# Feed-forward parts that read their inputs backwards, in another order, or from shifted places

## The edit

Each feed-forward part gets a way of its own to walk its inputs. The parts of layer 0 and of the first of the last two layers are read backwards (columns 255 to 0, the accumulator likewise); ffn_in1 takes the three products in the order hi x hi, lo x hi, hi x lo; ffn_out1 reads the even 64-byte lines (16 columns each) and then the odd ones; ffn_in2 and ffn_in3 have their inputs 32 and 128 bytes further on, ffn_out2 and ffn_out3 16 and 8 bytes, mlp_in1 32 bytes further on, and mlp_out1 64 bytes earlier (at 0 instead of 16 elements). The producers write to the new places. The lines that only pass these places on are left out below.

```diff
@@ -40,7 +40,7 @@
 ROPE_THETA, RET_BASE = 500000.0, 10000.0
 BIG = 1e30
 TILES2 = ((0, 128), (128, 128), (256, 16))
-S2_STRIDE, MLP_AT, ARENA_PLACE = 320, 16, 832
+S2_STRIDE, ARENA_PLACE = 320, 832
...
 GATES = GATE_F + A_HEADS
+
+
+TURNED_INPUTS = ("ffn_in0", "ffn_out0", "mlp_in0", "mlp_out0")
+ALTERNATE_LINES = ("ffn_out1",)
+WEIGHTS_FIRST = ("ffn_in1",)
+XN_AT = (48, 48, 56, 80)
+HIDDEN_AT = (0, 0, 4, 2)
+MLP_AT = (16, 0)
 
...
-        xn_hi = {S1: chunks(xn_parts, 48, DC, S1), S2: chunks(xn_parts, 0, DC, S2_STRIDE)[:, :, 0:S2]}
-        xn_lo = {S1: chunks(xn_parts, 48 + DC * S1, DC, S1),
-                 S2: chunks(xn_parts, DC * S2_STRIDE, DC, S2_STRIDE)[:, :, 0:S2]}
+        def xn_places(number):
+            return [48, XN_AT[number // 2]][number % 2] if number < 2 * DEPTH else 8 * (number == 2 * DEPTH + 3)
+
+        def xn_hi(number):
+            if number < 2 * DEPTH:
+                return chunks(xn_parts, xn_places(number), DC, S1)
+            return chunks(xn_parts, xn_places(number), DC, S2_STRIDE)[:, :, 0:S2]
+
+        def xn_lo(number):
+            if number < 2 * DEPTH:
+                return chunks(xn_parts, xn_places(number) + DC * S1, DC, S1)
+            return chunks(xn_parts, xn_places(number) + DC * S2_STRIDE, DC, S2_STRIDE)[:, :, 0:S2]
+
...
-        hid_hi, hid_lo = chunks(arena_r, 0, FFN, S1), chunks(arena_r, FFN * S1, FFN, S1)
-        mlp_hi, mlp_lo = (chunks(arena_r, MLP_AT + n * MLP * S2_STRIDE, MLP, S2_STRIDE)[:, :, 0:S2] for n in range(2))
+        hid_hi = [chunks(arena_r, at, FFN, S1) for at in HIDDEN_AT]
+        hid_lo = [chunks(arena_r, at + FFN * S1, FFN, S1) for at in HIDDEN_AT]
+        mlp_hi = [chunks(arena_r, at, MLP, S2_STRIDE)[:, :, 0:S2] for at in MLP_AT]
+        mlp_lo = [chunks(arena_r, at + MLP * S2_STRIDE, MLP, S2_STRIDE)[:, :, 0:S2] for at in MLP_AT]
...
-            def product(acc, hi, lo, src, first, last):
+            def product(acc, hi, lo, src, first, last, name=""):
 
 
                 src_hi, src_lo = src
+                if name in TURNED_INPUTS:
+                    acc, src_hi, src_lo = acc[:, ::-1], src_hi[:, ::-1], src_lo[:, ::-1]
+                if name in ALTERNATE_LINES:
+                    acc, src_hi, src_lo = (v.rearrange("p (a b c) -> p b a c", b=2, c=16) for v in (acc, src_hi, src_lo))
                 nc.tensor.matmul(acc, hi, src_hi, start=first, stop=False)
+                if name in WEIGHTS_FIRST:
+                    nc.tensor.matmul(acc, lo, src_hi, start=False, stop=False)
+                    return nc.tensor.matmul(acc, hi, src_lo, start=False, stop=last)
                 nc.tensor.matmul(acc, hi, src_lo, start=False, stop=False)
                 return nc.tensor.matmul(acc, lo, src_hi, start=False, stop=last)
 
...
                     last = product(acc, w_hi[sub % phase.subs][:, k % SUB, :], w_lo[sub % phase.subs][:, k % SUB, :], src(kk),
-                                   kk == 0, kk == phase.upo * phase.tiles - 1)
+                                   kk == 0, kk == phase.upo * phase.tiles - 1, phase.name)
...
-                return (lambda k: (xn_hi[n][:, k, :], xn_lo[n][:, k, :])), (lambda k: (x_split, DC * number + k + 1))
+                return (lambda k: (xn_hi(number)[:, k, :], xn_lo(number)[:, k, :])), (lambda k: (x_split, DC * number + k + 1))
```

More of the change, by code:

```diff
@@ L597, in first_units @@
                         last = product(acc(u), w_hi[c % phase.subs][:, u, :], w_lo[c % phase.subs][:, u, :], src(c),
-                                       c == 0, c == DC - 1)
+                                       c == 0, c == DC - 1, phase.name)
                     last.then_inc(sub_multiplied, 1)
@@ L1269, in _ @@
                 gated_pairs(ph[f"ffn_in{layer}"], layer, src, ready)
-                src, ready = hidden(hid_hi, hid_lo, f"ffn_in{layer}")
+                src, ready = hidden(hid_hi[layer], hid_lo[layer], f"ffn_in{layer}")
                 dense_outputs(ph[f"ffn_out{layer}"], src, S1, ready)
@@ L1286, in _ @@
                 post_sum(17 + 2 * layer, S2)
-                src, ready = hidden(mlp_hi, mlp_lo, f"mlp_in{layer}")
+                src, ready = hidden(mlp_hi[layer], mlp_lo[layer], f"mlp_in{layer}")
                 dense_outputs(ph[f"mlp_out{layer}"], src, S2, ready)
@@ L1467, in rounded @@
                         weight, col = scaled_by
-                        nc.scalar.activation(xn_hi[S2][:, :, :][:, bass.ds(i * per + o, 1), :].rearrange("p c t -> p (c t)"),
+                        nc.scalar.activation(xn_hi(2 * DEPTH + 3 * (k == 19))[:, :, :][:, bass.ds(i * per + o, 1), :].rearrange("p c t -> p (c t)"),
                                              h[:, i * per + o, :], ACT.Copy,
@@ L1511, in round_normed @@
                     act.wait_ge(xt_ready, c + 1)
-                    nc.scalar.activation(xn_hi[n][:, c, :], xt[:, c % 4, 0:n], ACT.Copy).then_inc(xh_ready, 1)
+                    nc.scalar.activation(xn_hi(number)[:, c, :], xt[:, c % 4, 0:n], ACT.Copy).then_inc(xh_ready, 1)
             def split_residual(k, phase, residues=False):
@@ L1522, in chunk @@
                         act.wait_ge(x_ready, first - DC + c + 1)
-                    hi, value = xn_hi[S1][:, c, :], x[:, c, :]
+                    hi, value = xn_hi((k + 1) // 2)[:, c, :], x[:, c, :]
                     if residues:
@@ L1577, in rounded @@
                     act.wait_ge(pair_done, i * 2 + (FREE_PAIRS + phase.pair0 + q + 1))
-                    nc.scalar.activation(hid_hi[:, i * 2 + q, :], ffn_part[:, slot, :], ACT.Copy).then_inc(part_hi, 1)
+                    nc.scalar.activation(hid_hi[layer][:, i * 2 + q, :], ffn_part[:, slot, :], ACT.Copy).then_inc(part_hi, 1)
                 def turn(i, after=None):
@@ L2189, in rest @@
                     dve.wait_ge(xh_ready, DC * number + c + 1)
-                    nc.vector.tensor_tensor(xn_lo[n][:, c, :], xt[:, c % 4, 0:n], xn_hi[n][:, c, :].bitcast(F32), ALU.subtract)\
+                    nc.vector.tensor_tensor(xn_lo(number)[:, c, :], xt[:, c % 4, 0:n], xn_hi(number)[:, c, :].bitcast(F32), ALU.subtract)\
                         .then_inc(x_split, 1)
@@ L2296, in rest @@
                     dve.wait_ge(xh_ready, DC * number + c + 1)
-                    lo, value, hi = xn_lo[S1][:, c, :], x[:, c, :], xn_hi[S1][:, c, :].bitcast(F32)
+                    lo, value, hi = xn_lo(number)[:, c, :], x[:, c, :], xn_hi(number)[:, c, :].bitcast(F32)
                     if residues:
@@ L2373, in rest @@
                     dve.wait_ge(xh_ready, i * per + (DC * number + o + 1))
-                    stt(xn_lo[S2][:, bass.ds(m, 1), :].rearrange("p c t -> p (c t)"), h[:, m, :],
+                    stt(xn_lo(number)[:, bass.ds(m, 1), :].rearrange("p c t -> p (c t)"), h[:, m, :],
                         param(weight, col, DC)[:, bass.ds(m, 1)],
-                        xn_hi[S2][:, bass.ds(m, 1), :].rearrange("p c t -> p (c t)").bitcast(F32), ALU.mult, ALU.subtract)\
+                        xn_hi(number)[:, bass.ds(m, 1), :].rearrange("p c t -> p (c t)").bitcast(F32), ALU.mult, ALU.subtract)\
                         .then_inc(x_split, 1)
@@ L2397, in rest @@
                     dve.wait_ge(xh_ready, DC * number + c + 1)
-                    stt(xn_lo[S2][:, c, :], h[:, c, :], param("norm_mlp", DC + c), xn_hi[S2][:, c, :].bitcast(F32),
+                    stt(xn_lo(number)[:, c, :], h[:, c, :], param("norm_mlp", DC + c), xn_hi(number)[:, c, :].bitcast(F32),
                         ALU.mult, ALU.subtract).then_inc(x_split, 1)
@@ L2477, in rest @@
                     dve.wait_ge(part_hi, i * 2 + (FFN * layer + q + 1))
-                    nc.vector.tensor_tensor(hid_lo[:, m, :], ffn_part[:, slot, :], hid_hi[:, m, :].bitcast(F32), ALU.subtract)\
+                    nc.vector.tensor_tensor(hid_lo[layer][:, m, :], ffn_part[:, slot, :], hid_hi[layer][:, m, :].bitcast(F32), ALU.subtract)\
                         .then_inc(part_lo, 1)
@@ L2531, in unit @@
                     m = i * phase.body + u
-                    split_hidden(mlp_hi[:, m, :], mlp_lo[:, m, :], part[:, u % 2, :], i * phase.body, u, first)
+                    split_hidden(mlp_hi[int(phase.name[-1])][:, m, :], mlp_lo[int(phase.name[-1])][:, m, :], part[:, u % 2, :], i * phase.body, u, first)
                 stream(phase, unit)
```

## The program it belongs to

```python
def _swiglu(h, w_in, w_out):
    a = h @ w_in
    return (jax.nn.silu(a[..., :FFN_HIDDEN]) * a[..., FFN_HIDDEN:]) @ w_out
...
        x = x + _rmsnorm(m, norm_w[i, 1])
        f = _swiglu(_rmsnorm(x, norm_w[i, 2]), ffn_w_in[i], ffn_w_out[i])
        x = x + _rmsnorm(f, norm_w[i, 3])
```

## The kernel as it stood

| | before |
|---|---|
| median of 3 executions | 2423.37 us (2418.41 to 2433.07) |
| profiled execution, from its first to its last instruction | 2427.9 us |
| TensorE (PE) busy | 2388.4 us, 98% |
| weight loads (PEld) busy | 2293.9 us, 94% |
| VectorE, ScalarE busy | 1705.2 us, 1360.3 us |
| HBM read | 383.07 MB, 158 GB/s over the span |

### One profiled run, no edit

How to read it: one execution, slowest core, us unless ns; L and a number is a source line. 1 busy time by engine, 2 the same in 40 slices (tenths; PEclk the granted TensorE clock), 3 DMA queues, 4 the chain that set the end, 5 groups by cost and what they waited for, 6 DMA issues and landing times.

```text
span 2427.9 us, 55624 instructions
## 1 busy us (share of the span) xinstructions
PE 2388.4 (98%) x20004; PEld 2293.9 (94%) x20004; DVE 1705.2 (70%) x3359; ACT 1360.3 (56%) x2806; POOL 3.4 (0%) x9
## 2 busy tenths in 40 slices
PE   8999999999999999999999999999999999999998
PEld 8899999889999999999998999999899999999998
DVE  7667667877658777776576667657566775677764
ACT  5556555375555545565555555557755444566443
POOL 0000000000000000000000000000000000000000
PEclk9999999999999999999999999999999999999999
DMA  7535564336654444456555456644444555434564
GB/s 238 178 123 166 182 199 157 106 105 182 197 172 133 138 130 138 140 165 194 195 157 174 128 165 187 203 161 155 139 123 143 168 174 175 129 111 140 175 179 130
DMA packets 103400, 385.75 MB, mean 159 GB/s; under 512 B 11344, under 2 KB 13520, under 8 KB 103024
## 3 DMA queue, kind: packets, MB, share of 16 engines
q1 hardware_dynamic: 102784, 381.78, 50.5%
q0 software_dynamic: 496, 2.38, 0.3%
HBM read 383.07 MB, written 1.05 MB: 158 GB/s over the span
## 4 chain that ended last, share of the span: by engine, by line
PE 90%; DVE 6%; ACT 2%; issue 1%; DMA 0%; DVEq 0%; ACTq 0%; SPq 0%
PE acc L526 26%; PE acc L527 25%; PE acc L528 25%; DVE weights_lo L2155 2%; PE acc L732 1%; PE acc L733 1%; PE acc L734 1%; PE acc L754 1%; ACT weights_hi L1313 1%; PE acc L821 1%; PE acc L844 1%; PE acc L866 1%; DVE y L2293 1%; DVE h L2304 1%; PE acc L667 1%
## 5 line engine op out<-in xcount | busy, mean ns | idle before, releaser
L2155 DVE TENSOR_TENSOR weights_lo<-weights,weights_hi 128x512 fp32r<-128x512 f32 (+1 forms) x1392 | 907.0, 682 | 413.1 <-ACT weights_hi L1313 408.8
L526 PE MATMUL acc<-xn_parts,weights_hi 128*128 128x256 f32 (+1 forms) x3456 | 988.8, 286 | 14.3 <-DVE xn_parts L2300 6.8
L527 PE MATMUL acc<-xn_parts,weights_hi 128*128 128x256 f32 (+1 forms) x3456 | 974.7, 282 | 0.0
L528 PE MATMUL acc<-xn_parts,weights_lo 128*128 128x256 f32 (+1 forms) x3456 | 974.4, 282 | 0.0
L1313 ACT ACTIVATE weights_hi<-weights 128x512 fp32r<-128x512 f32 (+1 forms) x1392 | 815.6, 620 | 260.7 <-PE acc L528 230.8
L526 PEld LDWEIGHTS acc<-xn_parts,weights_hi 128*128 128x128 f32 x3456 | 653.7, 189 | 30.7 <-issue 21.8
L528 PEld LDWEIGHTS acc<-xn_parts,weights_lo 128*128 128x128 f32 x3456 | 652.3, 189 | 0.0
L527 PEld LDWEIGHTS acc<-xn_parts,weights_hi 128*128 128x128 f32 x3456 | 650.9, 188 | 0.9
L526 PE MATMUL acc<-arena_r,weights_hi 128*128 128x256 f32 (+1 forms) x1792 | 510.0, 285 | 3.6 <-DVE arena_r L2796 1.2
L528 PE MATMUL acc<-arena_r,weights_lo 128*128 128x256 f32 (+1 forms) x1792 | 506.3, 283 | 0.0
L527 PE MATMUL acc<-arena_r,weights_hi 128*128 128x256 f32 (+1 forms) x1792 | 506.2, 282 | 0.0
(11 more groups left out here) (325 smaller groups left out, 2324.5 us busy)
## 6 DMA issues: line engine op xcount, KB each, us to landing
weights<-in_ffn_in SPq DMA_DIRECT2D x176, 512.0 KB, 3.8
weights<-in_ffn_out SPq DMA_DIRECT2D x64, 704.0 KB, 4.1
weights<-in_att_in SPq DMA_DIRECT2D x72, 512.0 KB, 3.5
weights<-in_mlp_in SPq DMA_DIRECT2D x64, 512.0 KB, 3.5
weights<-in_mlp_out SPq DMA_DIRECT2D x64, 512.0 KB, 3.5
weights<-in_ret_qk SPq DMA_DIRECT2D x32, 512.0 KB, 3.7
weights<-in_ret_v SPq DMA_DIRECT2D x32, 512.0 KB, 3.6
weights<-in_ret_g SPq DMA_DIRECT2D x32, 512.0 KB, 3.6
```

Of the source, the lines that this page charges most:

```text
L526: nc.tensor.matmul(acc, hi, src_hi, start=first, stop=False)
L527: nc.tensor.matmul(acc, hi, src_lo, start=False, stop=False)
L528: return nc.tensor.matmul(acc, lo, src_hi, start=False, stop=last)
L2155: nc.vector.tensor_tensor(w_lo[sub % phase.subs][:, 0:n, :], raw[slot][:, j * SUB:j * SUB + n, :], w_hi[sub % phase.subs][:, 0:n, :].bitca ...
```

## Expected

The prediction took TensorE to bound the kernel, by number of products times their distance. Possible gains of 9.5 and 19 us against a 19 us loss, parts of each, were put at a net 4 us less: 2419 us, range 2398 to 2455.

## Measured

The kernel now needs 0.73% more time.

The kernel became slower, by under one per cent: 2438.18 us (2434.47 to 2440.49, four runs) against 2423.82 us (2418.41 to 2433.07, four runs), a ratio of 1.0073 with a 95% interval of 1.0053 to 1.0094. The profiled execution after the change spans 2438.7 us, the one before 2427.9 us.

A forecast was written before the change was run, and what follows sets the result against it.

The forecast's parts named there:

- What bounds the kernel: Whole kernel: TensorE, busy 2388.4 us; time is the number of products times their distance, and only that distance can move.
- Two paces of the plain code, picked by something other than the address: Feed-forward parts: two paces some 4.5 ns apart, such as 117.1 and 112.6 ns for the same code and addresses.
- I expect parts of each: a net of some 4 us less: Whole kernel: gains and losses from parts changing pace both come in part, net some 4 us less, thus 2419 us.
- The loss side: ffn_in2, ffn_in3 and the four ffn_out: falling to the slower pace would cost 4224 x 4.5 ns = 19 us.
- The gain of 9.5 us: ffn_in0 and ffn_in1: reaching the faster pace would save 2112 x 4.5 ns = 9.5 us.
- The mlp parts: 3072 products of 272 columns: at the faster pace about 119.6 ns instead of 125.9, which could give 19 us.
- Backwards at twice the time: 3120 turned products: broken streaming of operand or accumulator doubles their time, about 365 us more, 2785 us.

## Review

### Why the prediction was wrong

It forecast 2419 us, about 4 us less than before, with a range of 2398 to 2455 us. The time lies inside that range, but it moved 14.4 us the other way, from 2423.82 to 2438.18 us.

**The main cause.** TensorE's distance between products is set by how a product's moving operand is read beside the weight tiles, and nearly every new way of reading is slower than the plain one at its best. Between the two traces the ffn parts (the ffn_in and ffn_out of each layer, with 256 columns) took 12.1 us more, the mlp parts 2.4 us less and all the rest 1.1 us more, together the 10.8 us by which the span grew. Read in the plain way, forwards and at the old place, such a part runs at 113.3 ns or at 117.8. Backwards it ran at 117.8 ns in six of six parts, in alternate lines at 121.3 in three of three, shifted by 32 bytes at 118.3, by 16 at 116.7 or 119.2, by 8 at 120.0, by 128 at 117.8; only the other order of the three products stayed at 113.3. With these ways of reading put into other layers the kernel took 21.8 us more than before on the same chip (2440.40 against 2418.65 us), and each pace went along. With the operand alone walked another way the paces were the same, with the accumulator alone the plain ones stayed. With the operand shifted by 64 bytes three parts ran at 120.0 ns; with operand and weights both moved by 64 bytes four ran at 117.8, and with the weights alone moved four ran at 118.7.

**What bounds the kernel: right.** The forecast took the time as the number of products times their distance, with nothing else moving. After the change VectorE and ScalarE are as busy as before, the clock is full, TensorE's busy time rose by 11.0 us and the span by 10.8.

**Two paces of the plain code, picked by something other than the address: right.** The same kernel traced again ran all eight ffn parts at 113.3 ns, four of which had been at 117.8 ns. The forecast's 4.5 ns between them is what start times give (117.8 - 113.3). These are 272 and nearly 283 cycles of the 2.4 GHz that a granted clock of 1.00 stands for. The Trainium skill, "TensorE: Matmul & The Clock Gate", section "Back-to-back issue gap", gives 262 cycles for an isolated product of 256 columns, and no part here came below 272.

**The step that failed: "I expect parts of each: a net of some 4 us less".** It took a new way of reading to be a new draw between the two paces, with gains and losses about even. It is not such a draw: most ways brought a pace of their own, which came again in other layers. Of the eight ffn parts seven came to 117.8 to 121.3 ns, some on paces that the profile of before doesn't show at all. The loss side had been priced at 19 us, for ffn_in2, ffn_in3 and the four ffn_out; they gave 4.67 + 3.76 + 2.19 + 4.06 + 0.56 + 0.99 = 16.2 us. That this is near 19 is in part luck: ffn_out2 and ffn_out3 were at 117.8 ns before already, so they could not fall to the slower pace, and falls between the two paces alone would have given 3168 x 4.5 ns = 14.3 us; ffn_out1, at 121.3 ns, lost more than the forecast allowed. The gain of 9.5 us, for ffn_in0 and ffn_in1, came to 4.1 us: ffn_in0, read backwards, stayed at 117.8 ns. And that gain, in ffn_in1, belongs to the pace which this part happened to have in that one trace of before, for the plain ffn_in1 ran as fast, 122.01 us, in two later traces.

**The mlp parts: the right side, far too large.** Up to 19 us less were set down for 3072 products of 272 columns at 119.6 ns. They gave 2.4 us: 272 columns went from 125.3 or 125.4 to 124.4 or 124.7 ns backwards and from 125.3 to 123.3 ns with the operand 64 bytes earlier. The forecast had scaled the faster pace of 256 columns to 272; no part of 272 columns came below 123.3 ns.

**Backwards at twice the time: it didn't happen.** As the strongest way to the other side the forecast had the turned products take twice as long, for 365 us more (from 2423 us that makes 2788, not the 2785 it gives). Backwards the distance was 117.8 ns, and the largest distance of any way of reading was 121.3 ns, 7% over 113.3. The Trainium skill's "SBUF — State Buffer", section "Door 1: The DMA port swizzle (why `[64,N]` ≈ `[32,N]`)", speaks of 16-byte lines, within which consecutive accesses run in full. Alternate 64-byte lines keep each such line whole and came out slowest, and a shift of 64 bytes cost 6.7 ns over the faster plain pace, so that rule doesn't tell these paces. The Trainium skill's "Advanced Engine Details and Errata", section "PSUM Cachelines", has every non-contiguous pattern in PSUM slow matmuls down a good deal; with the accumulator alone in alternate lines the parts were at 113.3 and 117.8 ns, the plain paces.

**What stays open.** Why plain code takes one pace or the other. The mixer phase att_in gives a hint: right behind a stretch of products at 120 ns its units of 24 plain products ran at 117.8 ns in 112 of 112 cases, and with operand and weights moved by 64 bytes, where that stretch was no longer at 120 ns, at 113.3 to 113.4 ns in 14 of 14. Nothing of the kind was tried in the ffn parts. Also why a shift by 128 bytes was never seen at 113.3 ns, in seven parts. That the pace hangs on the operand's place together with that of the weights was shown for 64 bytes, by seven parts with one of the two moved, by four with both moved, and by att_in; whether the distance alone counts, and why it should, was not shown. What the other engines read and write in the meantime was never varied by itself: it may have a share, though in a part shifted by 64 bytes each distance was 120 ns for 50 us of which VectorE was busy 31.9.

### What to carry to other kernels

When TensorE streams without waits, read its pace from start times, part by part, not from its busy share: 98% busy stood beside distances from 113.3 to 121.3 ns. Trace the unchanged kernel twice before a gain of a per cent is put down to a change, for its parts can differ by 12 us in 2420 between two runs. Keep the moving operand read forwards in one run, and treat its place relative to the weight tiles as something to measure: 64 bytes further on cost 6.7 ns a product in the parts of 256 columns, and 64 bytes earlier won 2 ns in mlp_out1.

### What the hardware showed that was not expected

- A part starts at a mixture of the two paces and then settles for good. In the first trace of before, the units of 24 products of ffn_in0 went at 114, 114, 118, 114, 113 ns and then at 118 for the other 39; in the second at 118, 118, 114, 114, 113, 114 and then at 113 for the other 38.
- Each pace is a repeating pattern of steps: 113, 113, 114 in the faster plain one; 117 to 119 in the slower one; 115, 118, 120 backwards; 116, 119, 125 when shifted by 8 bytes (115, 120, 125 in one trace); 120 throughout when shifted by 64. Backwards and the slower plain pace have the same mean, 117.8 ns, with different steps, so the mean alone doesn't tell which it is.
- Moving the weights by 64 bytes brought an unintended gain: att_in, whose operand moved along while a third of its weight tiles stayed in the arena, took 273.2 us instead of 278.1 to 278.2 us in all the other traces. Products with these tiles came 115.0 ns apart instead of 119.8, the others 114.0 instead of 116.9 to 117.2.
